# Seven-product weight quads: which two are made ahead, which buffer each takes, and the order of the first quad's products

**Trace summary.** One profiled execution on the slowest core, in us unless ns is written; L12 is line 12 of the kernel. 1 busy time (PEld: TensorE's weight loads), 2 busy tenths in 40 slices (PEclk: granted clock), 3 DMA queues, 4 the chain that ended last, 5 costly groups with the idle time before them and its releaser, 6 DMA issues.

```text
span 2802.2 us, 34047 instructions
## 1 busy us (share of the span) xinstructions
PE 2783.2 (99%) x13066; PEld 2294.5 (82%) x13066; DVE 2229.2 (80%) x2506; ACT 1578.9 (56%) x1796; POOL 2.6 (0%) x7
## 2 busy tenths in 40 slices
PE   9999999999999999999999999999999999999998
PEld 7888878888887888888888888888888888888887
DVE  6698855656778999999967678877678999999985
ACT  6644445544455666666656444444455666666664
POOL 0000000000000000000000000000000000000000
PEclk9999999999999999999999999999999999999999
DMA  9576646656876677766677666667676766676774
GB/s 329 157 226 203 204 151 213 199 192 202 265 214 223 210 248 246 238 218 235 219 251 218 225 199 217 200 206 223 206 235 202 250 219 233 218 248 233 248 234 148
DMA packets 372643, 617.01 MB, mean 220 GB/s; under 512 B 23041, under 2 KB 96385, under 8 KB 371841
## 3 DMA queue, kind: packets, MB, share of 16 engines
q1 hardware_dynamic: 372048, 614.51, 67.6%
q10 hardware_dynamic: 432, 0.32, 0.0%
HBM read 577.26 MB, written 2.10 MB: 207 GB/s over the span
## 4 chain that ended last, share of the span: by engine, by line
PE 89%; DVE 7%; issue 1%; ACT 1%; DMA 1%; ACTq 0%; DVEq 0%
PE ACC L927 76%; PE TB L934 7%; PE ACC L934 5%; DVE WLS L1704 1%; DVE FG L1719 1%; DVE TSL L1730 1%; DVE FG L1721 1%; DVE FG L1723 1%; DVE YBL L1730 1%; DVE YAL L1730 1%; DMA RAW<-in_w_up_dram 1%; ACT X L1549 0%; DMA RAW<-in_w_mlp_in_dram 0%; PE TB L1054 0%; DVE XTL L2272 0%
## 5 line engine op out<-in xcount | busy, mean ns | idle before, releaser
L1704 DVE TENSOR_TENSOR WLS<-RAW,WHS 128x1024 fp32r<-128x1024 f32 (+1 forms) x1023 | 1174.8, 1166 | 406.2 <-ACT WHS L1205 404.8
L1205 ACT ACTIVATE WHS<-RAW 128x1024 fp32r<-128x1024 f32 (+1 forms) x1023 | 1009.3, 1012 | 702.5 <-PE ACC L927 573.9
L927 PE MATMUL ACC<-WHS,XTH 128*128 128x512 f32 (+1 forms) x1692 | 658.3, 389 | 0.0
L927 PE MATMUL ACC<-WLS,XTH 128*128 128x512 f32 (+1 forms) x1692 | 655.4, 387 | 0.0
L927 PE MATMUL ACC<-WHS,XTL 128*128 128x512 f32 (+1 forms) x1692 | 655.3, 387 | 0.0
L927 PEld LDWEIGHTS ACC<-WHS,XTH 128*128 128x128 f32 x1692 | 317.9, 188 | 65.5 <-issue 0.4
L927 PEld LDWEIGHTS ACC<-WHS,XTL 128*128 128x128 f32 x1692 | 317.8, 188 | 64.8
L927 PEld LDWEIGHTS ACC<-WLS,XTH 128*128 128x128 f32 x1692 | 317.9, 188 | 64.0
L927 PE MATMUL ACC<-WHS,YAH 128*128 128x512 f32 x864 | 336.4, 389 | 0.0
L927 PE MATMUL ACC<-WLS,YAH 128*128 128x512 f32 x864 | 336.3, 389 | 0.0
L927 PE MATMUL ACC<-WHS,YAL 128*128 128x512 f32 x864 | 336.3, 389 | 0.0
(11 more groups left out here) (397 smaller groups left out, 3347.3 us busy)
## 6 DMA issues: line engine op xcount, KB each, us to landing
RAW<-in_w_in_dram SPq DMA_DIRECT2D x255, 512.0 KB, 4.5
RAW<-in_w_mlp_out_dram SPq DMA_DIRECT2D x128, 512.0 KB, 5.8
RAW<-in_w_down_dram SPq DMA_DIRECT2D x128, 512.0 KB, 5.6
RAW<-in_w_mlp_in_dram SPq DMA_DIRECT2D x115, 512.0 KB, 4.5
RAW<-in_w_up_dram SPq DMA_DIRECT2D x115, 512.0 KB, 4.6
RAW<-in_w_gate_dram SPq DMA_DIRECT2D x96, 512.0 KB, 4.3
YT<-HT SPq DMA_DIRECT2D x208, 128.0 KB, 3.2
RAW<-in_w_branch_dram SPq DMA_DIRECT2D x48, 512.0 KB, 4.1
```

What stands on the lines that cost most here:

```text
L927: ins = e.matmul(ACC[:, 2 * (b % 2) + half, 0:n], p[:, k, xs], q[:, t, 0:n], start=(k == 0 and m == 0 and b not in SEEDED), stop=(k == nk ...
L1205: e.activation(halves(WHS, u)[:, :, 0:n], RAW[u % NRAW][:, ts, 0:n], ACT.Copy).then_inc(hi, 1)
L1704: e.tensor_tensor(l, r, h, ALU.subtract).then_inc(lo, 1)
```

**Timings so far.**

| | before |
|---|---|
| time, median of 3 | 2805.14 us |
| the profiled execution | 2803.97 us, span 2802.2 us |
| PE busy | 2783.2 us (99%), granted clock 0.999 |
| VectorE (DVE) busy | 2229.2 us (80%) |
| ScalarE (ACT) busy | 1578.9 us (56%) |
| chain of waits | PE 89%, DVE 7%, issue 1%, ACT 1%, DMA 1% |
| ACT cast of one full unit (L1205) | 1012 ns mean |
| DVE cut of one full unit (L1704) | 1166 ns mean |
| one matmul of an o stage | 43.53 us for 192 |

**Task.**

```python
x = x + jnp.square(jax.nn.relu(h2 @ w_mlp_in[l])) @ w_mlp_out[l]     # block 1
...
x = x + jnp.square(jax.nn.relu(h2 @ w_up[l])) @ w_down[l]            # block 2; 2048 -> 8192 -> 2048
return rmsnorm_2(x, g_final)
```

**Change tried.** Of each later pair, quads 0 and 1 are made ahead instead of 0 and 3; quad 1 takes set H, quad 2 set Y and quad 4 H, quads 3 and 6 T, quad 5 Y. A first pair uses the seven-product form for quads 0, 2, 4, 6 instead of 0, 2, 3, 5. In the first quad of every pair, TensorE's products of the second unit come in another order, and the waits on the three steps of the input sums (`xs_lo`) and on the second bank stand beside the products that need them.

```diff
-    FIRST_I = (0, 2, 3, 5)
-    MADE_AHEAD = (0, 3)
-    SETS = ("T", "Y", "T", "H", "Y", "T", "H")
+    FIRST_I = (0, 2, 4, 6)
+    MADE_AHEAD = (0, 1)
+    SETS = ("T", "H", "Y", "T", "H", "Y", "T")
...
             if m == 0:
                 if rec.first:
-                    e.wait_ge(xs_lo, 3 * (n // 7 + 1))
+                    e.wait_ge(xs_lo, 3 * (n // 7) + 1)
                     e.wait_ge(acc[b0 % 2], b0 // 2)
                 three(acc_bank(b0, 0), sums(S_A), w[0], rec.first, rec.last)
                 three(TB[0][:, :], x(2 * i + 1, 0), w[1], i == 0, False).then_inc(mm, 1)
                 return
+            if rec.first:
+                e.wait_ge(t_lo, 2 * rec.q + 2)
+                three(TB[2][:, :], x(2 * i + 1, 1), weight_sums(T4), True, False)
+                e.wait_ge(xs_lo, 3 * (n // 7) + 2)
+                three(acc_bank(b0, 1), sums(S_2), weight_sums(T2), True, False)
+                e.wait_ge(xs_lo, 3 * (n // 7) + 3)
+                three(TB[1][:, :], sums(S_4), w[1], True, False)
+                e.wait_ge(acc[(b0 + 1) % 2], (b0 + 1) // 2)
+                three(acc_bank(b0 + 1, 0), sums(S_1), weight_sums(T1), True, False)
+                three(acc_bank(b0 + 1, 1), sums(S_3), weight_sums(T3), True, False).then_inc(mm, 1)
+                return
             three(TB[1][:, :], sums(S_4), w[1], i == 0, False)
             e.wait_ge(t_lo, 2 * rec.q + 1)
             three(acc_bank(b0, 1), sums(S_2), weight_sums(T2), rec.first, rec.last)
-            if rec.first:
-                e.wait_ge(acc[(b0 + 1) % 2], (b0 + 1) // 2)
             three(acc_bank(b0 + 1, 0), sums(S_1), weight_sums(T1), rec.first, rec.last)
```

**Effect.** About level: a run takes 0.27% more time than it did.

After the change the kernel takes 2811.46 us (median of 8 runs, 2810.44 to 2812.2), before it 2803.65 us (8 runs, 2802.46 to 2805.68): ratio 1.0027, 95% interval 1.0016 to 1.0038. It is 7.8 us slower. The profiled execution's span is 2809.9 us against 2802.2 us.

The account below looks back on a forecast made before the run. VectorE was taken to bound each later pair, at quad 6's weights. From 2805.1 us, about +10 for the twelve later pairs and −3 for the two first pairs gave 2812 us, range 2800 to 2819.

Parts of the forecast that it names:

- VectorE bounds a pair at quad 6: In the twelve later pairs PE's products run end to end until quad 6, whose first product waits for VectorE's low part.
- The balance of the stretch: Later pairs: Y low sums end at 1122.4, not 1119.88; 22.6 us remain; quad 6 0.7 to 0.9 later, about +10 us.
- TensorE's own order hardly matters in the later pairs: First quad of later pairs: removing the copy-out wait, 3.5 us in twelve pairs, gains nothing, being lost again before quad 6.
- The first pairs win 3 us: Two first pairs: the 2.1 us wait for the last input sums goes, and quads 0, 2, 4, 6 spread VectorE's work; −3 us.
- The other side: Later pairs: ScalarE's quad 2 cuts finish before the stage ends, PE regains 0.9 us a pair; about 2793 us; faster 0.17.

**Why the prediction was right.**

**The main cause.** The change puts the Y set, which is free only when the o stage ends, from quad 1 to quad 2. With that, ScalarE's cuts of quad 2 come behind its copy-out of the last o bank, which waits for the same end, and the Y cast comes behind the cuts. VectorE starts the Y low sums 3.75 us after the stage's end instead of 1.16, has one quad of cuts less to do from there on, and reaches quad 6's weights 0.97 us later, while TensorE stands. A later pair with its o stage takes 84.22 us instead of 83.26. In the traces the twelve pairs lose 10.6 us, the two first pairs win 3.6, and the kernel is 7.8 us slower. With the old sets and quads made ahead put back, and the rest of the change kept, the kernel took 2800.12 us instead of 2811.46 and the period was 83.26; with the copy-out alone moved behind the Y cast, 2798.34 us. The first of these two runs shows which part of the change costs, the second that it costs by ScalarE's queue; in it the weight tile also landed some 0.4 us earlier against the stage's end, which accounts for less than a third of the gain at that point.

**VectorE bounds a pair at quad 6.** The prediction had TensorE run without a stop until quad 6 and wait there for VectorE's low part. Right. TensorE's wait there grew to 19.5 us in twelve pairs, and every other wait in the pairs is gone.

**The balance of the stretch.** The prediction set the 2.6 us by which the Y low sums end later (1122.4 instead of 1119.88) against the 1.82 us of quad 3's cuts that leave the stretch behind them, 0.7 to 0.9 us a pair, some 10 us in twelve. Measured, from the stage's end: the low sums end 6.11 us after it instead of 3.52, and from there quad 6's cut follows after 22.8 us instead of 24.41. So 2.6 later and 1.6 shorter: 0.97 a pair. The prediction's own sum gives 0.71 (1145.0 less 1144.29); that it took up to 0.9 has no row behind it. Most of what was missing is in the cuts: their row overlaps its neighbours. Before the change it starts 0.08 us before the low sums ahead of it end, and the next instruction starts 1.74 us after it:

```profile
1124.25 2.35 DVE L1730 TENSOR_TENSOR TSL<-FG,TSH 128x1024 fp32r<-128x1024 f32 x2
1126.52 1.82 DVE L1704 TENSOR_TENSOR WLS<-RAW,WHS 128x1024 fp32r<-128x1024 f32 x2
1128.26 1.22 DVE L1719 TENSOR_TENSOR FG<-RAW 128x1024 f32<-128x1024 f32 x1
```

That the total came so near is in part luck. The forecast was +7 us on a base of 2805.1, and measured were +7.8 on 2803.65. An ordinary pair's 0.96 would have made 11.5 us of the forecast 10; one pair that had been long even before the change brought it to 10.6 in the traces, and the first pairs won more than was taken for them.

**TensorE's own order hardly matters in the later pairs.** Right. With the old order put back alone the wait at quad 6 stayed 19.5 us. And with the old sets but the new order the wait for the copy-out (3.5 us) was gone, 9.1 us were waited at quad 6, and the period was 83.26, as before the change: the time won at the pair's start was lost before quad 6, as forecast.

**The first pairs win 3 us.** They win 3.6 in the traces, and with the old sets put back alone, where the later pairs take what they took before the change, the kernel is 3.5 us faster than before. The order of products is 1.8 of it by the medians (2813.28 with the old order); the rest is left for the spread of the quads 0, 2, 4, 6, which was not run by itself.

**The other side.** The prediction's way to a faster kernel was that ScalarE gets quad 2's cuts out before the stage ends, about 2793 us. Worked out from its own terms (2805.1 less 3 and twelve times 0.9) it would have been 2791. Moving the copy-out behind the Y cast got the full one of these cuts out before the stage's end, and the kernel took 2798.34 us. The mechanism holds and the size was 5 us too good: the copy-out, now behind the Y cast, comes too late for TensorE (3.2 us of waits in twelve pairs), and in some pairs quad 6 still makes it wait (1.0 us in four). So the period is 82.8 to 84.1 us, 83.1 in the mean, and not the 82.3 of a stream without a stop; why single pairs take longer was not traced.

**Busy time.** The Trainium skill (Trainium Kernel Development and Optimization, Performance Expectations) calls matmul busy time a bad metric for how close a kernel is to roofline, because matmuls are pipelined. This trace agrees in so far as the busy share did not show the loss: PE busy went from 2783.2 to 2779.1 us, 99% both times, while the span grew by 7.7 us.

**What to carry to other kernels.**

When a buffer comes free only at the end of a stage, look at what else in each in-order queue waits for that same end, and count from it to the next place where the bounding engine is needed; giving the buffer to a later user does not help if that user's other work lands behind the wait. A wait taken off the fast engine is worth nothing while a slower engine still sets a later point of the same period: it comes back there, as the 9.1 us at quad 6 did with the old sets and the new order. And a copy that the next stage needs only a few microseconds later can go behind the cast that the bounding engine needs now: here that alone took the changed kernel from 2811.46 to 2798.34 us, though the copy itself then came late by 3.2 us in twelve pairs.

**What was not expected of the hardware.**

A stop of TensorE costs more than the wait that the trace lists. At quad 6 of one pair of the changed kernel 1.62 us are listed and 1.9 us are lost (2.00 us to the next start and 0.34 to the one after it, against 0.227 each in a full stream). Before the change the chain left PE at quad 6 of the pair shown with no wait listed on that matmul, and it started 0.44 us after the last one:

```profile
1145.12 0.39 PE L934 MATMUL TB<-TSH,XBL 128*128 128x512 f32 x1
1145.56 0.50 PE L934 MATMUL ACC<-WHS,XTH 128*128 128x512 f32 x1
```

So the 3.5 us listed at the copy-out before the change stood for more: by the distances between starts, the twelve later pairs lost 7.2 us there and 5.5 at quad 6, where 1.0 was listed, some 12.6 in all against 82.3 us a pair.
